# Hybrid decoder layer on 8 cores: normed tokens of tiles 1 to 3 turned by a transposing DMA of SyncE instead of TensorE transposes and a ScalarE copy

## Chip, cores and metric

The kernel runs on the 8 cores of one Trainium2 chip. Each core computes one of the 8 prompts and 16 of the 128 decoding samples, with the same program and no traffic between cores. The metric is the device time in microseconds (us) of the slowest core. The engines are named TensorE (PE, its weight loads PEld), VectorE (DVE), ScalarE (ACT), GpSimd (POOL) and SyncE (SP). SP only issues DMAs and waits; POOL issues some DMAs too.

## What is computed

One layer of a decoder on a prompt of 2048 tokens of width 1024. Cut to what matters (the sample path, with one token for each of the 128 samples, is the same with a cache):

```python
def _rmsnorm(x, g):
    y = xf * lax.rsqrt(jnp.mean(xf * xf, axis=-1, keepdims=True) + EPS) * g
def _layer(x, ...):
    xn = _rmsnorm(x, norm1_g)                        # "n1"
    z = jnp.einsum('btd,de->bte', xn, w_in)          # 1024 -> 1792
    xr, gr, q, k, v = jnp.split(z, IN_SPLITS, axis=-1)
    xc, new_conv = _causal_conv(xr, conv_buf, conv_w, conv_b)
    hs, h_last = _rglru(xc, h0, ...)                 # gated linear recurrence
    rec = hs * jax.nn.gelu(gr)
    att = _prompt_attention(q, k, v, attn_sinks)     # window of 128, 8 heads of 64
    mix = jnp.concatenate([_rmsnorm(rec, rec_norm_g), _rmsnorm(att, attn_norm_g)], axis=-1)
    h = x + jnp.einsum('bte,ed->btd', mix, w_out)
    hn = _rmsnorm(h, norm2_g)                        # "n2"
    ff = jax.nn.silu(hn @ w_gate) * (hn @ w_up)      # width 2816
    y = h + ff @ w_down
```

A final RMSNorm follows. The projections contract over the width, so the normed tokens are needed with the width on the partitions: that turning of `xn` and `hn` is what the change is about.

## The kernel before

**Tiles and stages.** A core works through 4 tiles of 512 tokens (u = 0 to 3), each of 4 blocks of 128 tokens (s = 0 to 3). Stage t (-1 to 4) runs the FFN of tile t on TensorE, and between its pieces the front of tile u = t + 1 (input projection, recurrence, attention, output projection, norm n2) and the norm n1 of tile t + 2. Stage -1 has no FFN: it converts the weights, and computes the front of tile 0 and the n1 of tiles 0 and 1. Stage 1 (`RT`) also runs the samples' FFN.

**What sets the order.** The order is written out by hand. `timetable(t)` (L143) turns the tables `STEADY` and `STARTS` (L128 to L137) into tasks that start in one of the stage's 68 slots, and slot j also holds FFN unit j (a gate or up unit of 8 matmuls for j mod 34 under 22, a down unit above). Each of the five engine programs walks the same list and issues its part of each step (`walk`, L410), in that order and with no reordering; between engines there are only semaphores. So whatever an engine waits for, all of its later steps wait behind it.

**The norm task** has five steps, one slot after another: step 0, ACT squares and sums the block (L740); step 1, POOL makes 1/sqrt (L1215, L1218); step 2, DVE writes the normed block as bf16 into `XN` (n1 L940, n2 L943), one of two buffers that all norms share in turn (`norm_slots`, L216), after the reader of what stood there; step 3, PE transposes it, 8 times 128x128, into a PSUM bank (L433); step 4, ACT copies the bank into `XT1` (for n1) or `XT2` (for n2) (L748). `XT1` and `XT2` are single buffers of 512 tokens. `XT1` is free again once the last input projection of the tile before has run ("win", "gr", 3), `XT2` once the last gate and up units of the tile before have ("up", slot 55). In the steady stages the n2 blocks start in slots 53, 55, 57, 62 and the n1 blocks in 29, 38, 48, 56; step 2 comes two slots later.

**Who reads them.** `kv` (L444) and `rg` (L466) wait for the last n1 block of a tile, and run `chunk` (L435, matmuls L441) on `XT1`. The FFN's gate and up units wait in slot 0 for the last n2 block, and run L581 on `XT2`; the down units are L610.

**PSUM.** The transposes take their bank from the same pool `MB` as the projections, the attention and the output projection; a bank is handed out by age, and who takes it waits for its last reader.

**SP's queue.** SP stores each converted FFN unit for the later stages (`store`, L1334: `wf_scr<-WF`, in stages 0 and 1), reloads units (`load`, L1330: `WF<-wf_scr`, from the end of stage 0 on), where a load waits until the unit 9 places earlier has been used and, if that one was stored, until the store has landed. It also loads the next tokens to be normed into `XSTG` (L1400), a single buffer, so each such load waits for the `XN` of the block before; the residual's tokens (L1393); and stores the results (L1379). POOL issues the loads of the unconverted units (L1290).

## Time and profile before

| | |
|---|---|
| device time, median of 3 runs | 821.61 us (820.81 to 822.81) |
| span of the profiled execution, slowest core (first to last instruction) | 818.1 us (all cores: 813.7 to 818.1) |
| PE matmul busy | 731.5 us (89%) |
| DVE, ACT, POOL busy | 456.2, 369.1, 194.5 us |
| mean granted TensorE clock, all cores | 0.957 to 0.966 of full speed |
| DMA, both queues | 40.8% (SP) and 21.9% (POOL) of the 16 engines' time |

The page comes from one execution taken by the profiler. Its own time is known as the span of 818.1 us, which goes from the first to the last instruction of its slowest core; the runs' median lies 3.5 us above that span, for what comes ahead of and behind the instructions and for the difference between executions. The views used below are the busy time of each engine in stretches (one for each stage), the list of waits (an engine, its line, and whom it waited for), the order of time of one engine in a short stretch, the chain of work that ended last, and the DMA issues with the time from issue to landing. In the order of time, a row is: start in us, duration in us, engine, line, operation, out<-in, count, and in brackets how long the engine had been idle and who ended that.

### The profile page before, as it was taken

What the parts mean: (1) busy time and instruction counts of PE and PEld (TensorE: products, weight loads), DVE (VectorE), ACT (ScalarE), POOL (GpSimd) and SP (SyncE); (2) the same over time, 40 slices, a digit from 0 to 9 for tenths busy, and PEclk for the clock granted to TensorE, in tenths of its full rate; (3) what the DMA queues carried; (4) which work ended last, traced back from release to release, by engine and by line L of the source; (5) the groups of instructions that cost most, each with busy time, mean ns of one, the idle gap of its engine ahead of it and who ended that gap; (6) DMA issues with size and microseconds to landing.
All of it is one profiled execution on the core that took longest, in us unless ns stands there. A gap on an engine that the chain in (4) does not pass through costs nothing.

```text
span 818.1 us, 14968 instructions; the slowest of 8 cores (813.7 to 818.1 us)
## 1 busy us (share of the span) xinstructions
PE 731.5 (89%) x4661; PEld 367.0 (45%) x4746; DVE 456.2 (56%) x915; ACT 369.1 (45%) x666; POOL 194.5 (24%) x376
## 2 busy tenths in 40 slices
PE   1966399988989899999898999999889999999994
PEld 1433245545435454555454555544444444444441
DVE  3698752759356464466475563485565654633333
ACT  5487644483636452365555352455734433210102
POOL 3071711233254241214162031113030010100001
PEclk9996589999899999999999999999999999999998
DMA  8996132784877998299766675465733334845542
GB/s 237 321 233 153 51 108 40 127 177 69 204 138 167 179 199 166 71 242 255 168 143 166 158 190 133 124 216 173 190 97 117 109 95 141 260 137 164 153 116 103
DMA packets 61341, 128.63 MB, mean 157 GB/s; under 512 B 7648, under 2 KB 10880, under 8 KB 61104
## 3 DMA queue, kind: packets, MB, share of 16 engines
q1 hardware_dynamic: 46432, 101.84, 40.8%
q0 software_dynamic: 14832, 25.83, 21.9%
q8 instruction: 40, 0.66, 0.3%
q14 instruction: 37, 0.30, 0.2%
HBM read 127.48 MB, written 28.12 MB: 190 GB/s over the span
## 4 chain that ended last, share of the span: by engine, by line
PE 70%; issue 7%; DVE 7%; ACT 6%; DMA 6%; POOL 2%; SPq 1%; DVEq 0%; POOLq 0%; ACTq 0%
PE FB L581 31%; PE FB L610 14%; PE MB L441 7%; PE MB L550 6%; DMA wf_scr<-WF 3%; PE FB L441 2%; DMA RES<-w_in 2%; ACT P L815 1%; DVE XC L990 1%; PE MB L433 1%; PE FB L599 1%; PE MB L520 1%; ACT L804 1%; DVE MB L1022 1%; PE MB L561 1%
## 5 line engine op out<-in xcount | busy, mean ns | idle before, releaser
L581 PE MATMUL FB<-XT,WF 128*128 128x512 bf16 x1369 | 317.5, 380 | 3.1 <-issue 0.6
L581 PEld LDWEIGHTS FB<-XT,WF 128*128 128x128 bf16 x1408 | 134.5, 98 | 159.3 <-issue 7.4
L610 PE MATMUL FB<-WF,FFT 128*128 128x512 bf16 x638 | 152.1, 384 | 3.5 <-DVE RES L1085 2.1
L847 ACT ACTIVATE TH<-FB 128x512 f32<-128x512 f32 x88 | 52.6, 598 | 167.8 <-PE FB L581 167.4
L1076 DVE SCALAR_TENSOR_TENSOR TH<-TH,FB 128x512 f32<-128x512 f32 x88 | 60.3, 685 | 119.9 <-PE FB L581 119.0
L1290 POOL DMA_DIRECT2D WF<-w_ffn x102 | 59.0, 581 | 195.9 <-PE MB L561 55.0
L610 PEld LDWEIGHTS FB<-WF,FFT 128*128 128x128 bf16 x660 | 62.2, 99 | 73.8 <-issue 8.6
L441 PE MATMUL MB<-XT,WIN 128*128 128x512 bf16 x317 | 76.7, 384 | 0.6
L1085 DVE TENSOR_TENSOR RES<-FB,RES 128x512 f32<-128x512 f32 x64 | 42.2, 690 | 60.0 <-PE FB L610 48.4
L1215 POOL TENSOR_SCALAR SM<-SM 128x1 f32<-128x1 f32 (+1 forms) x68 | 15.9, 234 | 233.7 <-ACT JUNK L740 221.4
L1078 DVE SCALAR_TENSOR_TENSOR FFT<-FB,TH 128x512 bf16<-128x512 f32 x88 | 60.9, 692 | 9.4
L815 ACT ACTIVATE P<-MB,SM 128x256 bf16<-128x256 f32 x112 | 44.1, 473 | 29.2 <-DVE SM L1022 23.2
L740 ACT ACTIVATE JUNK<-RES 128x1024 bf16<-128x1024 f32 x36 | 38.0, 1055 | 37.4 <-DVE RES L1085 25.1
L441 PEld LDWEIGHTS MB<-XT,WIN 128*128 128x128 bf16 x328 | 31.6, 99 | 35.9 <-issue 1.9
L748 ACT COPY XT<-MB 128x1024 bf16<-128x1024 bf16 x28 | 28.2, 1010 | 42.2 <-PE MB L433 42.2
L1218 POOL TENSOR_TENSOR SM<-SM,PW 128x1 f32<-128x1 f32 (+1 forms) x68 | 42.1, 620 | 10.4 <-POOL SM L1215 0.5
L1022 DVE CUSTOM_DVE_ANT_0 MB<-MB,MASK,NSINK 128x256 f32<-128x256 f32 x96 | 40.8, 486 | 2.6 <-PE MB L514 2.6
L990 DVE SCALAR_TENSOR_TENSOR XC<-XR,COLS,XC 128x512 f32<-128x512 f32 x48 | 36.1, 751 | 5.3
L1067 DVE SCALAR_TENSOR_TENSOR RES<-MB,SM,RES 128x512 f32<-128x512 f32 x28 | 20.9, 750 | 30.7 <-PE MB L550 30.7
L1266 POOL TENSOR_TENSOR SM<-SM,COLS 128x4 f32<-128x4 f32 x32 | 10.9, 342 | 97.8 <-DVE SM L1022 70.7
L433 PE MATMUL MB<-IDB,XN 128*128 128x128 bf16 (+1 forms) x232 | 19.0, 229 | 16.0 <-DVE XN L940 16.0
L1001 DVE TENSOR_TENSOR_SCAN TI<-XR,HCAR,TI 128x512 f32<-128x512 f32 x16 | 25.7, 1615 | 7.7 <-POOL TI L1241 7.6
(250 smaller groups left out, 886.5 us busy)
## 6 DMA issues: line engine op xcount, KB each, us to landing
WF<-wf_scr SPq DMA_DIRECT2D x162, 256.0 KB, 3.0
WF<-w_ffn POOLq DMA_DIRECT2D x94, 256.0 KB, 6.5
wf_scr<-WF SPq DMA_DIRECT2D x64, 256.0 KB, 6.8
RES<-xp SPq DMA_DIRECT2D x16, 512.0 KB, 8.2
y_p<-RES SPq DMA_DIRECT2D x16, 512.0 KB, 4.7
RES<-w_in SPq DMA_DIRECT2D x14, 512.0 KB, 7.4
XSTG<-xp SPq DMA_DIRECT2D x9, 512.0 KB, 8.2
RES<-w_out SPq DMA_DIRECT2D x8, 512.0 KB, 5.6
```

The costliest lines, as they stand in the source:

```text
L441: ins = e.matmul(ps[:, :], WIN[:, ch, c, :], XT1[:, c, :], start=(c == 0), stop=(c == 7))
L550: ins = e.matmul(ps[:, :], x, WOUT[:, c, dh * 512:(dh + 1) * 512], start=(c == 0), stop=(c == 7))
L581: ins = e.matmul(FB[ib][:, :], w, XT2[:, c, :], start=(c == 0), stop=(c == 7))
L610: ins = e.matmul(FB[s][:, :], FFT[:, fl * 512 + s * 128:fl * 512 + (s + 1) * 128], w, start=(fl == 0), stop=(fl == HF - 1))
L815: e.activation(P[m % 2][:, hc * 256:(hc + 1) * 256], MB.of(("sc", u, m, hc // 2))[:, (hc % 2) * 256:(hc % 2 + 1) * 256], AF.Exp, bias=SM[: ...
L847: e.activation(TH[:, f % 2, :], FB[2 * fl % 4][:, :], AF.Tanh, scale=0.5).then_inc(*done("th", t, f))
L990: e.scalar_tensor_tensor(xc[:, :], xr[:, j:j + 512], cw(j), xc[:, :], ALU.mult, ALU.add).then_inc(*done("conv", u, c, j))
L1022: e.tensor_tensor_reduce(sc, sc, MASK[:, 0, :], scale=-1.0, scalar=NSINK[:, 4 * cp + hc:4 * cp + hc + 1], op0=ALU.add, op1=ALU.min, accum_ ...
L1076: e.scalar_tensor_tensor(TH[:, f % 2, :], TH[:, f % 2, :], 1.0, FB[(2 * fl + 1) % 4][:, :], ALU.add, ALU.mult).then_inc(*done("thu", t, f))
L1078: e.scalar_tensor_tensor(FFT[:, fl * 512:(fl + 1) * 512], FB[2 * fl % 4][:, :], 0.5, TH[:, f % 2, :], ALU.mult, ALU.mult).then_inc(*done(" ...
L1085: e.tensor_tensor(x, FB[s][:, :], x, ALU.add).then_inc(*done("add", t, h, dh, s))
L1290: e.dma_start(out=WF[:, n % NW, 0:width(n)], in_=wf_d[n % UNITS, :, 0:width(n)]).then_inc(*landed(*unit_landed(n)))
```

## The change

The tables of slots stay as they are. For the norms n1 and n2 of tiles 1, 2 and 3 (`by_dma`: not of tile 0, nor of the samples), steps 3 and 4 of the norm task are gone from PE and ACT. In step 3 SP waits for `XN` and for `XT1` or `XT2` to be free, and issues one DMA that transposes the 128x1024 block of bf16 into `XT1` or `XT2`. The readers (`kv`, `rg`, the first FFN unit) wait for all four landings, each with a semaphore of its own, and the next writer of that `XN` buffer waits for the landing where it waited for PE's transposes. These are 24 blocks: 4 in stage -1, 8 in stage 0, 8 in stage 1, 4 in stage 2.

```diff
@@ helpers @@
+    def by_dma(kind, u):
+        return kind in ("n1", "n2") and u > 0
+    def turned(kind, u, s):
+        return (f"l_{kind}t{s}" if by_dma(kind, u) else "xt"), kind, u, s
+    def xn_read(kind, u, s):
+        return turned(kind, u, s) if by_dma(kind, u) else ("norm_t", kind, u, s)
@@ PE: norm, kv and rg, ffn @@
-            if k == 3 and kind not in ("f", "fs"):
+            if k == 3 and kind not in ("f", "fs") and not by_dma(kind, u):
...
-                pe.wait_ge(*after("xt", "n1", u, 3))
+                for s in range(4):
+                    pe.wait_ge(*after(*turned("n1", u, s)))
...
-                if not jj and not h:
-                    pe.wait_ge(*after("xt", "n2", t, 3))
+                for s in range(0 if jj or h else 4):
+                    pe.wait_ge(*after(*turned("n2", t, s)))
@@ ACT: norm @@
-            if k == 4 and kind not in ("f", "fs"):
+            if k == 4 and kind not in ("f", "fs") and not by_dma(kind, u):
@@ DVE: norm @@
-                dve.wait_ge(*after("norm_t", *before[n - 1]))
+                dve.wait_ge(*after(*xn_read(*before[n - 1])))
@@ SP: norm @@
+            if k == 3 and by_dma(kind, u):
+                sp.wait_ge(*after("xn", kind, u, s))
+                sp.wait_ge(*(after("win", "gr", u - 1, 3) if kind == "n1" else after("up", u - 1, NF - 1)))
+                dst = XT1 if kind == "n1" else XT2
+                e.dma_start_transpose(out=dst[:, :, s * 128:(s + 1) * 128], in_=XN[XNSLOT[(kind, u, s)]][:, :]).then_inc(*landed(*turned(kind, u, s)))
```

How the instructions stand, where the prediction speaks of them. Lines are those of each kernel's own file: L433, L441, L550, L581, L610, L1330, L1334 and L1400 of before are L445, L453, L564, L595, L624, L1342, L1346 and L1417 of the changed one.

PE at the end of stage 2 and the start of stage 3, before. `XT<-WF` with 512 columns is the FFN's gate and up; the L433 rows are the last n2 block of tile 3:

```order
L610 MATMUL FB<-WF,FFT 128x512 [waits s_wf2,s_wf3]
L610 MATMUL FB<-WF,FFT 128x512 x7
L433 MATMUL MB<-IDB,XN 128x128 [waits s_xn,s_xt]
L433 MATMUL MB<-IDB,XN 128x128 x7
L610 MATMUL FB<-WF,FFT 128x512 x8
L610 MATMUL FB<-WF,FFT 128x512 [waits s_wf4,s_wf5]
L610 MATMUL FB<-WF,FFT 128x512 x11
L581 MATMUL FB<-XT,WF 128x512 [waits s_xt,s_wf6,s_add]
```

The same place in the changed kernel:

```order
L624 MATMUL FB<-WF,FFT 128x512 [waits s_wf2,s_wf3]
L624 MATMUL FB<-WF,FFT 128x512 x15
L624 MATMUL FB<-WF,FFT 128x512 [waits s_wf4,s_wf5]
L624 MATMUL FB<-WF,FFT 128x512 x11
L595 MATMUL FB<-XT,WF 128x512 [waits s_l_n2t0,s_l_n2t1,s_l_n2t2,s_l_n2t3,s_wf6,s_add]
```

The eight transposes and their waits are gone, and the first FFN matmul of the tile waits for four DMAs in place of ACT's last copy.

SP in stage 1, slots 28 to 36, before (the names are the DMAs' destinations and sources; `s_st` and `s_wfc` are the landings of stores and loads of units):

```order
L1334 DMA wf_scr<-WF 128x1024 [waits s_wfc7]
L1330 DMA WF<-wf_scr 128x1024 [waits s_piece,s_st7]
L1334 DMA wf_scr<-WF 128x1024 [waits s_wfc0]
L1330 DMA WF<-wf_scr 128x1024 [waits s_piece,s_st0]
L1334 DMA wf_scr<-WF 128x512 [waits s_wfc2]
L1330 DMA WF<-wf_scr 128x1024 [waits s_piece,s_st2]
L1400 DMA XSTG<-xp 128x1024 [waits s_xn]
```

The same place in the changed kernel:

```order
L1346 DMA wf_scr<-WF 128x1024 [waits s_wfc7]
L1342 DMA WF<-wf_scr 128x1024 [waits s_piece,s_st7]
L1393 DMA_TRANSPOSE XT<-XN 128x8x128 [waits s_xn,s_win]
L1346 DMA wf_scr<-WF 128x1024 [waits s_wfc0]
L1342 DMA WF<-wf_scr 128x1024 [waits s_piece,s_st0]
L1346 DMA wf_scr<-WF 128x512 [waits s_wfc2]
L1342 DMA WF<-wf_scr 128x1024 [waits s_piece,s_st2]
L1417 DMA XSTG<-xp 128x1024
```

The transpose of the first n1 block of tile 3 stands ahead of two stores, two reloads and the load of the next block's tokens, and it brings the wait for `XN` forward to there.

## Rows read from the trace of the kernel before

**Rows 1.** Stretches: length, PE, PEld, DVE, ACT, POOL busy, PE clock, DMA share, GB/s.
```profile
70.00:100.00 30.00, 15.77 (x131) 9.98 (x129) 24.03 (x49) 23.21 (x46) 14.96 (x22) 0.61 0.28 92
...
132.00:326.00 194.00, 180.81 (x1112) 91.63 (x1131) 111.36 (x241) 95.87 (x174) 66.07 (x123) 0.98 0.80 154
326.00:514.00 188.00, 181.25 (x1490) 95.93 (x1516) 104.90 (x232) 91.07 (x168) 50.12 (x94) 0.99 0.70 170
514.00:691.00 177.00, 169.46 (x964) 81.95 (x981) 101.48 (x208) 81.98 (x149) 27.32 (x57) 0.99 0.47 137
```
**Rows 2.** Waits of PE from 130 us on: who waited, for whom, us, times, longest.
```profile
PE MB L520 <- ACT P L815: 6.9, 5, 3.5
PE MB L528 <- ACT PTS L828: 3.1, 2, 1.8
PE MB L537 <- ACT PTS L828: 2.4, 1, 2.4
```
**Rows 3.** PE in order of time, end of stage 0's gate and up units.
```profile
298.25 0.61 PE L433 MATMUL MB<-IDB,XN 128*128 128x128 bf16 x8
298.69 1.89 PE L581 MATMUL FB<-XT,WF 128*128 128x512 bf16 x7
300.42 0.61 PE L433 MATMUL MB<-IDB,XN 128*128 128x128 bf16 x8
```
**Rows 4.** DMA issues: operation, count, KB each, median us to landing.
```profile
WF<-wf_scr SPq DMA_DIRECT2D x162, 256.0 KB, 3.0
...
wf_scr<-WF SPq DMA_DIRECT2D x64, 256.0 KB, 6.8
```
**Rows 5.** SP's own time for one load of a unit, by its line.
```profile
L1330 SPq DMA_DIRECT2D WF<-wf_scr x170: 319/320/1804, 312.2 to 793.6; - x170
```
**Rows 6.** DVE in order of time, end of stage 0.
```profile
304.48 1.29 DVE L943 SCALAR_TENSOR_TENSOR XN<-RES,SM,GB 128x1024 bf16<-128x1024 f32 x1 [1.12 <-POOL SM L1218]
308.72 0.75 DVE L1067 SCALAR_TENSOR_TENSOR RES<-MB,SM,RES 128x512 f32<-128x512 f32 x1 [2.95 <-PE MB L550]
...
315.89 1.28 DVE L943 SCALAR_TENSOR_TENSOR XN<-RES,SM,GB 128x1024 bf16<-128x1024 f32 x1
```
**Rows 7.** DVE in order of time, end of stage 1.
```profile
488.20 1.28 DVE L943 SCALAR_TENSOR_TENSOR XN<-RES,SM,GB 128x1024 bf16<-128x1024 f32 x1
...
491.95 1.28 DVE L943 SCALAR_TENSOR_TENSOR XN<-RES,SM,GB 128x1024 bf16<-128x1024 f32 x1 [1.00 <-PE MB L433]
497.63 1.34 DVE L1085 TENSOR_TENSOR RES<-FB,RES 128x512 f32<-128x512 f32 x2 [4.40 <-PE FB L610]
...
505.14 1.28 DVE L943 SCALAR_TENSOR_TENSOR XN<-RES,SM,GB 128x1024 bf16<-128x1024 f32 x1 [1.10 <-POOL SM L1218]
```
**Rows 8.** DVE in order of time, n2 blocks 0 and 3 of tile 3, end of stage 2.
```profile
664.89 1.28 DVE L943 SCALAR_TENSOR_TENSOR XN<-RES,SM,GB 128x1024 bf16<-128x1024 f32 x1
...
682.13 1.28 DVE L943 SCALAR_TENSOR_TENSOR XN<-RES,SM,GB 128x1024 bf16<-128x1024 f32 x1
```
**Rows 9.** PE in order of time: first FFN matmuls of tiles 1, 2 and 3.
```profile
326.61 1.89 PE L581 MATMUL FB<-XT,WF 128*128 128x512 bf16 x8
...
515.82 1.89 PE L581 MATMUL FB<-XT,WF 128*128 128x512 bf16 x8
...
691.13 2.11 PE L581 MATMUL FB<-XT,WF 128*128 128x512 bf16 x8
```
**Rows 10.** The chain that ended last, stage 1: start us, us, what.
```profile
418.54 6.54 DMA wf_scr<-WF
```
**Rows 11.** ACT in order of time, stage 1.
```profile
435.00 1.06 ACT L740 ACTIVATE JUNK<-XSTG 128x1024 bf16<-128x1024 f32 x1 [1.81 <-DMA XSTG<-xp]
```
**Rows 12.** Loads of `XSTG`, by their line.
```profile
DMA to landing us min/median/max: 4.5/9.0/13.9
```
**Rows 13.** SP's load of unit 34 of stage 1, and its first use on PE.
```profile
409.75 0.32 SPq L1330 DMA_DIRECT2D WF<-wf_scr  x1
...
423.87 1.89 PE L581 MATMUL FB<-XT,WF 128*128 128x512 bf16 x8
```

More of the change, by code:

```diff
@@ L468, in rg @@
             if k == 0:
-                pe.wait_ge(*after("xt", "n1", u, 3))
+                for s in range(4):
+                    pe.wait_ge(*after(*turned("n1", u, s)))
                 chunk(XR_[a], ("xr", u, a), "xr", u, a)
@@ L740, in norm @@
                 e.activation(JUNK[0:R, :], src, AF.Square, accum_out=SM[0:R, so:so + 1]).then_inc(*done("sq", kind, u, s))
-            if k == 4 and kind not in ("f", "fs"):
+            if k == 4 and kind not in ("f", "fs") and not by_dma(kind, u):
                 act.wait_ge(*after("norm_t", kind, u, s))
                 dst = {"n1": XT1, "n2": XT2, "sn": XTS[0], "n2s": XTS[1]}[kind]
-                if kind == "n1" and u:
-                    act.wait_ge(*after("win", "gr", u - 1, 3))
                 if kind == "n2":
-                    act.wait_ge(*(after("up", u - 1, NF - 1) if u else after("xn", "n1", 1, 3)))
+                    act.wait_ge(*after("xn", "n1", 1, 3))
                 e.copy(dst[:, :, s * R:(s + 1) * R], bf(MB.of(("nt", kind, u, s))).rearrange("p (k t) -> p k t", k=8)[:, :, 0:R]).then_inc(*done("xt", kind, u, s))
```

## Prediction

> **What bounds the kernel now.** I read the busy time in stretches first (late stage -1, then stages 0, 1 and 2, in us of each engine). From 132 us on PE's matmuls fill 181 of 194 us in stage 0, 181 of 188 in stage 1 and 169 of 177 in stage 2, at 0.98 to 0.99 of the full clock; late in stage -1 they fill only 15.8 of 30 us, at 0.61 [rows 1]. So in stages 0 to 2, which hold 20 of the 24 moved blocks, what PE no longer does is worth its full time, as long as nothing makes PE wait in its place. The list of waits then says whom PE waits for from 130 us on: the three largest groups are all for ACT, 6.9 + 3.1 + 2.4 = 12.4 us, and PE's transposes waiting for `XN` are not among them [rows 2]. PE bounds this kernel; SP, DMAs and ACT count only where they hold it up.
>
> **What is removed.** Eight transposes of a block keep PE from its next matmul for 298.69 - 298.25 = 0.44 us; the 0.61 us in the row is the modelled, overlapping duration [rows 3]. 24 blocks are 10.6 us. In stage -1 the first two of tile 1's four blocks fall where PE is half idle [rows 1], and I count them at nothing: 22 x 0.44 = **9.7 us off the path**. ACT loses 24 copies; what hides them is that ACT is busy for about half of each stage [rows 1], so I count nothing. At best a third of PE's 12.4 us on ACT goes with them, 4 us [rows 2]. The transposes' PSUM bank also leaves the pool; no row shows a bank wait, so nothing.
>
> **What is added.** 24 DMAs of 256 KB on SP's queue. No row shows a transposing DMA, so its time T from issue to landing is bounded by the nearest ones, plain moves of the same 256 KB on the same queue: 3.0 us (median reload of a unit) and 6.8 us (median store) [rows 4]. I take 6 us, near the upper end, because most of the 24 fall into stages 0 and 1, where the DMA engines are busy for 0.80 and 0.70 of the time [rows 1] and where the stores are. SP's own time for one is bounded by 0.32 and 1.80 us, the median and the longest of its reloads [rows 5]; I take the longest, since the operation is another one than those. That is 24 x 1.8 = 43 us of a queue that mostly waits. Their bytes, 6.3 MB, are 5% of what the core moves, and I give them no cost of their own.
>
> What covers T, place by place:
> - *DVE.* The next writer of a buffer waits for the landing. At the end of stage 0 the DMA of n2 block 0 cannot start before the last up matmul, at 300.42 [rows 3]. At T = 6 it lands at 306.4; block 2 is written at 304.48 before, so DVE stands 1.9 us. Behind it DVE was idle for 2.95 us [rows 6]: covered up to T = 7.0. In stage 1 block 1 is written by 488.20 + 1.28 = 489.48 and lands at 495.5; block 2 was written at 491.95 and is 3.5 us late, with 4.40 us idle behind it [rows 7]: covered up to T = 6.9.
> - *Start of a tile.* The last n2 block is ready at 317.17, 506.42 and 683.41 [rows 6, 7 and 8], and the tile's first FFN matmul runs at 326.61, 515.82 and 691.13 [rows 9]: 9.4, 9.4 and 7.7 us, less 0.44 as PE comes earlier. T = 6 fits.
> - *Reloads behind a transpose in SP's queue.* The load issued at 409.75 is first used at 423.87 [rows 13]: 14 us, of which 3.0 go to its landing [rows 4]. 1.8 us more are hidden. SP's new wait for `XN` stands in the slot where PE had it, and before that slot's reloads, so it has the same 11 us of cover.
> - *Loads of `XSTG` behind a transpose.* These have no cover. In stage 1 SP goes from store to store (one landing took 6.54 us) [rows 10], and the load stands behind them in its order. ACT waited 1.81 us for that load at 435.00 [rows 11], and in that time its copy for the attention stood behind it: that is the 2.4 us wait of PE for ACT's `PTS` [rows 2]. What delays the load goes straight to PE: at least SP's 0.32 us, at most a whole landing of 6.8 us. I take 2.0 us, SP's 1.8 and a little of the data; the other loads behind a transpose, in stages 0 and 1, together 1.0 us, since ACT is late there by less. **3.0 us added.**
>
> **The sum.** -9.7 + 3.0 = -6.7 us. Against the profiled execution's own span: 818.1 - 6.7 = 811.4 us. The median of the runs stands 3.5 us above that span: 821.6 - 6.7 = 814.9, **815 us**.
>
> The Trainium skill speaks on both sides. "Advanced Engine Details and Errata", section X-Bar Transpose (TRN2), says that transposing DMAs are as fast as regular ones; by it T stays between the two rows above and the sum stands. "VectorE: DVE Perf Modes", section The three transpose paths, gives 1309 ns for a 128x128 block by DMA against 390 ns on TensorE, and advises TensorE where the result may go to PSUM. If the eight blocks of one DMA went one after another at that price, T would be an estimated 10.5 us, and the last rival below would give 863 us. TensorE's side of that rule the trace corrects: here it is 0.44 us for eight blocks [rows 3].
>
> **The rivals.**
> 1. *Quicker.* T is near 3 us and ACT's relief shows. No `XSTG` load is held by more than the issue: -9.7 + 0.6 - 4 = -13.1 at the very best; I put the case at -11, 811 us, down to 808. For it: reloads land in 3.0 us [rows 4]. Against: PE's waits on ACT are for exponentials that follow on PE and DVE, not for ACT's copies. Chance 0.12.
> 2. *Given back.* The queue is as slow for transposes as for stores, so the `XSTG` load on the path is late by a whole 6.8 us and the others by 2 us together: -9.7 + 8.8 = -0.9, 821 us. For it: `XSTG` loads already take 9.0 us in the median and up to 13.9 [rows 12], and one store in SP's chain 6.54 [rows 10]. Against: a plain move of this size costs SP 0.32 us. Chance 0.17.
> 3. *Slower: transposes go one at a time and are slow.* At the end of each stage four DMAs must follow each other before the next tile's first FFN matmul. Stage 0: from 300.42 to 326.61, 26.2 us [rows 3, 9]; stage 1: from 489.48 to 515.82, 26.3 us [rows 7, 9]; stage 2: from 664.89 + 1.28 to 691.13, 25.0 us [rows 8, 9]. If one takes T with the queue to itself, PE waits 12T - 77.5 us in all, once T is above 6.5 us or so. The sum turns from faster to slower at 12T = 77.5 + 6.7, **T = 7.0 us**. At 9.0 us, the median of the `XSTG` loads [rows 12], it is 108 - 77.5 = 30.5 us: 815 + 30.5 = 845 us. At 8 us it is 18.5: 833 us. For it: no row shows a transposing DMA, so nothing but size and queue ties T to those rows; and the DMA engines are 0.70 to 0.80 busy in two of the three stages [rows 1]. Against: both plain moves of this size stay under 7.0 us [rows 4]. Chance 0.25.
>
> That the change does nothing on PE is excluded: its rows for the 24 blocks are gone from PE's order, and PE is the bound.
>
> **How the numbers follow.** A measurement of this kernel can tell about 0.3%, 2.5 us, from no change. The forecast has 0.46 (813 to 819), rival 1 0.12, rival 2 0.17, rival 3 0.25. Faster by over 0.3% is the forecast and rival 1, 0.58; within 0.3% is rival 2, 0.17; slower is rival 3, 0.25. The range goes from 808, the low end of rival 1, to 835, which is rival 3 up to T = 8.2 us (12 x 8.2 - 77.5 = 20.9 us); above it I leave 0.14, below it 0.03.
>
> **What would show it.** Right: no matmuls of PE on `XN` after the first tile's; 24 `XT<-XN` issues on SP with a median landing of 5 to 7 us and at most 1.8 us of SP each; PE's first FFN matmul of a tile not waiting for a DMA; PE's wait for ACT behind the `XSTG` load of stage 1 at some 4.4 us instead of 2.4; the gain spread over stages 0 to 2, 3 us or so in each of 0 and 1 before what is added. Wrong: landings over 7 us, or SP held for several us by one issue, and then DVE's writes of `XN` and PE's first FFN matmul waiting for `XT<-XN`; reloads of units landing late enough for PE's FFN matmuls to wait for them. If landings stay under 7 us and the time does not fall, rival 2's wait at the `XSTG` loads must be the place.

## The result, and the profile of the changed kernel

The changed kernel takes 829.02 us (median of 4 runs, 827.11 to 830.84) against 821.21 us (4 runs, 820.38 to 822.81) of the kernel before, run beside it on the same chip. The ratio is 1.0084, 95% interval 1.0053 to 1.0115: 7 to 8 us **slower**, where 7 us faster was forecast. The profiled execution took 827.11 us; its slowest core is core 6, with a span of 825.3 us. The clocks of all cores, 0.953 to 0.969, are about those of before (0.957 to 0.966), so this is no matter of TensorE's clock. Some executions of the runs below were disturbed and are left out of the medians and ratios, and since the runs were made beside different executions of the kernel before, they are compared by ratio.

The stretches of the changed kernel, core 6 (columns as in [rows 1]: busy us and instructions by engine, granted clock, busy share of the DMA engines, GB/s):

```profile
70.00:100.00 30.00, 15.52 (x114) 8.77 (x113) 23.28 (x48) 21.98 (x45) 14.39 (x21) 0.61 0.40 106
132.00:326.00 194.00, 176.06 (x1044) 86.27 (x1043) 108.56 (x237) 86.50 (x164) 64.87 (x121) 0.97 0.82 156
326.00:514.00 188.00, 178.61 (x1426) 91.73 (x1424) 105.58 (x233) 83.86 (x160) 51.23 (x95) 0.99 0.82 180
514.00:691.00 177.00, 167.42 (x964) 79.54 (x962) 101.80 (x208) 78.44 (x144) 27.38 (x57) 0.99 0.56 144
```

PE has less to do, and is busy for less of each stretch than before (core 6 of before: 185.6 and 184.4 us in the second and third; core 4, in [rows 1]: 180.8 and 181.3). What has risen is the last share but one: the DMA engines are busy for 0.82 of stage 1 instead of 0.70, although the bytes grew by a twentieth. The transposing DMAs themselves, core 6 (SP's time of one in ns, who waited for them, and their landings in us):

```profile
L1393 SPq DMA_TRANSPOSE XT<-XN x24: 1232/1276/3373, 80.2 to 693.7; - x24
...
who waited for it (us, times):
...
  DVE XN L952: 5.8, 1
  PE FB L595: 3.0, 1
...
DMA to landing us min/median/max: 3.0/5.2/11.0
```

And the landings of their neighbours (before, in the same view: 3.0, 6.8 and 8.2 us); then their queue and the count of packets, against 61341 packets and a q1 share of 40.8% before:

```profile
WF<-wf_scr SPq DMA_DIRECT2D x162, 256.0 KB, 3.3
wf_scr<-WF SPq DMA_DIRECT2D x64, 256.0 KB, 7.4
XSTG<-xp SPq DMA_DIRECT2D x9, 512.0 KB, 8.4
...
DMA packets 86682, 134.88 MB, mean 163 GB/s; under 512 B 32992, under 2 KB 36224, under 8 KB 86448
...
q1 hardware_dynamic: 71776, 108.13, 47.1%
```

The median landing is 5.2 us, under the 6 forecast, and no neighbour's median has moved by more than 0.6 us. Over all eight cores the weight stores land after 6.9 us in the median before, and after 6.8 with the change. But 25341 more packets (1056 for each of the 24) take 47.1% x 825.3 - 40.8% x 818.1 = 55 us more of the 16 engines' time. Who waits, some of the groups on core 6 (us in total, times, longest):

```profile
POOL WF L1302 <- DMA wf_scr<-WF: 38.4, 6, 11.0
DVE XN L952 <- POOL SM L1230: 15.1, 9, 4.1
ACT JUNK L754 <- DMA XSTG<-xp: 14.0, 4, 6.7
DVE O L1070 <- POOL SM L1230: 9.5, 6, 5.0
DVE XN L955 <- DMA XT<-XN: 7.4, 4, 4.2
```

Two of these on the profiled core of before, core 4:

```profile
POOL WF L1290 <- DMA wf_scr<-WF: 30.0, 5, 9.5
ACT JUNK L740 <- DMA XSTG<-xp: 5.5, 3, 1.9
```

Over the eight cores, POOL's wait for the stores was 6.4 to 32.3 us before and is 35.5 to 54.1 now; ACT's wait for `XSTG` was 1.0 to 5.5 and is 10.0 to 16.7. PE's own list names none of it directly: a single wait of 3.0 us is for a transposing DMA (0 to 3.3 us over the cores), the others are for DVE, ACT and POOL.

**Where the time is lost.** DVE multiplies `FFT` 88 times in either kernel (L1078, now L1090). I took the start of each on every core, counted from that core's first load, and the median over the eight cores. The difference from the kernel before, in us, at five of them (the last column is the start of stage 3, after which no run moves by more than 1.0 us):

| run | start of stage 0 | middle of stage 0 | start of 1 | start of 2 | start of 3 |
|---|---|---|---|---|---|
| the change | 0.6 | -1.5 | 5.0 | 9.3 | 7.1 |
| e1, no turning | 1.6 | -0.2 | -1.7 | -7.2 | -9.3 |
| e2, plain, 2 KB pieces | 1.1 | -0.5 | 1.4 | 2.1 | 0.7 |
| e3, plain, 256 B pieces | 0.9 | 0.7 | 4.3 | 3.9 | 2.2 |
| e5, n1 a slot later | 1.9 | -0.9 | 4.9 | -0.1 | -1.1 |
| e9, behind the stores | 0.7 | 0.1 | 6.4 | 4.7 | 2.9 |
| e7, n1 alone | 1.8 | -0.8 | 7.9 | 8.2 | 7.7 |
| e8, n2 alone | 0.3 | 1.4 | 0.0 | -3.3 | -5.1 |
| e14, n1 of tile 2 alone | 0.7 | 0.9 | 7.4 | 5.3 | 5.3 |
| e17, the same, plain | -0.5 | 0.4 | 3.1 | 1.0 | 0.6 |
| e13, all but n1 of tile 2 | 0.8 | -0.9 | -1.9 | -3.3 | -4.2 |
| e15, before, half stores | 0.9 | 2.0 | 0.9 | -1.6 | -1.1 |
| e16, the change, half stores | 1.2 | -0.3 | 4.0 | 4.6 | 2.8 |

So the change gains until the middle of stage 0 (slot 34), loses 6.5 us in its second half, 4.3 in stage 1, and gains 2.2 in stage 2. Stage 2 is the one where the DMA engines are busy for half the time, and n1 is not in it. This column is of the median core; the time of a run is that of its slowest, and the two can differ.

The second half of stage 0 in more detail. Before, stretch 240 to 310 us, core 4 (with the stretch ahead of it) and then core 6:

```profile
132.00:240.00 108.00, 98.35 (x614) 51.08 (x623) 61.31 (x137) 56.69 (x100) 33.88 (x59) 0.97 0.73 136
240.00:310.00 70.00, 66.56 (x415) 32.83 (x422) 42.82 (x95) 34.96 (x68) 28.89 (x57) 1.00 0.90 174
...
240.00:310.00 70.00, 69.09 (x443) 34.23 (x440) 44.16 (x99) 34.96 (x68) 28.91 (x57) 1.00 0.92 178
```

The same stretch of the changed kernel, core 6:

```profile
240.00:310.00 70.00, 60.70 (x349) 27.96 (x349) 40.20 (x91) 29.02 (x62) 27.75 (x55) 0.98 0.93 169
```

The stage's mean of 0.80 [rows 1] had hidden a stretch at 0.90 and more. There is little room there, and after the change PE is busy for 60.7 of 70 us instead of 69.1. The chain of waits of that stretch (start, us, what) shows how a transfer reaches PE:

```profile
265.01 0.77 DVE XN L952
...
265.84 0.33 SPq L1417
...
266.22 1.31 SPq L1393
...
267.62 11.46 DMA wf_scr<-WF
...
279.61 0.54 POOL WF L1302
...
280.56 0.57 POOL SM L1230
...
281.30 0.06 DVE O L1070
...
285.49 0.61 PE MB L534 x8
```

`XN` is written, SP issues the `XSTG` load (L1417), the transpose (L1393) and then the weight stores that stand behind them; a store lands 11.46 us later; POOL, which must not overwrite that unit of `WF` before, had been waiting for it for 11.0 us, and the small operations behind that wait in POOL's order are the statistics of norms and attention (`SM`) which DVE, and then PE's `MB` matmuls, need. `XN` of the next block comes out of the same statistics, so it is a **loop**: `XN`, SP, store, POOL, `XN`.

The loop is there before the change too. The same turn on core 6 of before, where no transpose stands between the `XSTG` load and the stores:

```profile
264.75 0.77 DVE XN L940
...
265.58 0.33 SPq L1400
...
266.00 10.14 DMA wf_scr<-WF
...
276.68 0.53 POOL WF L1290
```

The store now leaves 1.8 us after the load instead of 0.4, and takes 11.46 us instead of 10.14. POOL's wait for stores alone does not make a loss: with n2 alone (e8) it is 17.3 to 49.1 us over the cores, and that kernel is faster than before. The other way in is the `XSTG` load. ACT, same core (start, us, what, and in brackets the wait before it):

```profile
258.06 1.06 ACT L754 ACTIVATE JUNK<-XSTG 128x1024 bf16<-128x1024 f32 x1 [2.65 <-DMA XSTG<-xp]
...
297.02 1.06 ACT L754 ACTIVATE JUNK<-XSTG 128x1024 bf16<-128x1024 f32 x1 [6.72 <-DMA XSTG<-xp]
```

The second of these is late by 6.72 us, and all that ACT has next in its order is late with it.

### The profile page after: what moved, and what is told of

Same layout as the page of the kernel before. It is cut to its first block, busy times and chain, and to the rows that moved or that the text cites. A ratio compares the mean times of both kernels' runs of the same rounds, so it can differ in the third digit from the quotient of the medians.

```text
span 825.3 us, 14637 instructions; the slowest of 8 cores (818.3 to 825.3 us)
## 1 busy us (share of the span) xinstructions
PE 730.5 (89%) x4554; PEld 356.8 (43%) x4554; DVE 454.8 (55%) x915; ACT 346.3 (42%) x642; POOL 193.0 (23%) x376
## 3 DMA queue, kind: packets, MB, share of 16 engines
q1 hardware_dynamic: 71776, 108.13, 47.1%
## 4 chain that ended last, share of the span: by engine, by line
PE 60%; DMA 14%; DVE 7%; issue 7%; ACT 5%; POOL 3%; SPq 2%; DVEq 0%; POOLq 0%; ACTq 0%
PE FB L595 27%; PE FB L624 12%; DMA wf_scr<-WF 9%; PE MB L453 6%; PE MB L564 4%; PE FB L453 3%; DMA XT<-XN 2%; DMA RES<-w_in 2%; PE FB L613 1%; ACT P L827 1%; DVE XC L1002 1%; PE MB L534 1%; PE FB L564 1%; ACT L816 1%; SPq L1393 1%
## 5 line engine op out<-in xcount | busy, mean ns | idle before, releaser
L595 PE MATMUL FB<-XT,WF 128*128 128x512 bf16 x1408 | 321.4, 380 | 3.5 <-DMA XT<-XN 3.0
L595 PEld LDWEIGHTS FB<-XT,WF 128*128 128x128 bf16 x1408 | 134.5, 98 | 163.2 <-issue 11.2
L624 PE MATMUL FB<-WF,FFT 128*128 128x512 bf16 x660 | 155.8, 387 | 6.4 <-DVE RES L1097 4.3
L624 PEld LDWEIGHTS FB<-WF,FFT 128*128 128x128 bf16 x660 | 62.7, 99 | 81.3 <-issue 15.7
L453 PE MATMUL MB<-XT,WIN 128*128 128x512 bf16 x312 | 74.9, 385 | 0.0
L1227 POOL TENSOR_SCALAR SM<-SM 128x1 f32<-128x1 f32 (+1 forms) x68 | 17.2, 252 | 231.9 <-ACT JUNK L754 219.3
L1090 DVE SCALAR_TENSOR_TENSOR FFT<-FB,TH 128x512 bf16<-128x512 f32 x88 | 60.9, 692 | 9.4
L453 PEld LDWEIGHTS MB<-XT,WIN 128*128 128x128 bf16 x312 | 30.1, 99 | 34.5 <-issue 1.9
L1034 DVE CUSTOM_DVE_ANT_0 MB<-MB,MASK,NSINK 128x256 f32<-128x256 f32 x96 | 40.8, 488 | 2.7 <-PE MB L528 2.7
L1278 POOL TENSOR_TENSOR SM<-SM,COLS 128x4 f32<-128x4 f32 x32 | 10.7, 334 | 98.3 <-DVE SM L1034 70.8
L453 PE MATMUL FB<-XT,WIN 128*128 128x512 bf16 x104 | 28.9, 432 | 1.4 <-DVE WIN L961 1.4
L564 PE MATMUL MB<-WOUT,REC 128*128 128x512 bf16 x112 | 28.7, 379 | 1.5 <-ACT XTS L760 1.5
```

The lines of the kernel that those rows point to most:

```text
L453: ins = e.matmul(ps[:, :], WIN[:, ch, c, :], XT1[:, c, :], start=(c == 0), stop=(c == 7))
L564: ins = e.matmul(ps[:, :], x, WOUT[:, c, dh * 512:(dh + 1) * 512], start=(c == 0), stop=(c == 7))
L595: ins = e.matmul(FB[ib][:, :], w, XT2[:, c, :], start=(c == 0), stop=(c == 7))
L624: ins = e.matmul(FB[s][:, :], FFT[:, fl * 512 + s * 128:fl * 512 + (s + 1) * 128], w, start=(fl == 0), stop=(fl == HF - 1))
L1090: e.scalar_tensor_tensor(FFT[:, fl * 512:(fl + 1) * 512], FB[2 * fl % 4][:, :], 0.5, TH[:, f % 2, :], ALU.mult, ALU.mult).then_inc(*done(" ...
```

## The experiments

Theory A: the 24 DMAs cost the DMA engines' time, where these are full. Against it stood that TensorE's part was not worth what I thought (B), that any DMA in that place costs the same (C), that only the order of `XSTG` loads and transposes matters (D, later G with the stores), that all blocks cost alike (E), and that SP's queue, not the engines, is the cost (F). A ratio is always to the kernel before, run beside it.

**e1 to e4: the removal alone, the DMA alone, and its form.** e1 leaves out the turning of the 24 blocks altogether:

```diff
-        return (f"l_{kind}t{s}" if by_dma(kind, u) else "xt"), kind, u, s
+        return ("xn" if by_dma(kind, u) else "xt"), kind, u, s
@@ SP: norm @@
-                e.dma_start_transpose(out=dst[:, :, s * 128:(s + 1) * 128], in_=XN[...][:, :])
```

> The changed kernel without its 24 transposing DMAs: the 24 blocks are left out of the turning altogether (no TensorE transposes, no ScalarE copy, no DMA; the readers wait for XN instead), so XT1 and XT2 keep old tokens from the second tile on. Theory A (the removal is worth what was forecast, and the 24 DMAs cost it back and more): 821 - 9.7 = 811 to 812 us, and q1 back at 334 us of its 16 engines. Theory B (the 0.44 us per block was never on the path, since TensorE only waits longer elsewhere): 818 us or more.

e2 and e3 put plain DMAs in the transposing ones' place, so the tokens are not turned:

```diff
-                e.dma_start_transpose(out=dst[:, :, s * 128:(s + 1) * 128], in_=XN[...][:, :])
+                e.dma_start(out=dst[:, 2 * s:2 * s + 2, :], in_=XN[...][:, :].rearrange("p (k t) -> p k t", k=2))           # e2
+                e.dma_start(out=dst[:, :, s * 128:(s + 1) * 128], in_=XN[...][:, :].rearrange("p (k t) -> p k t", k=8))     # e3
```

> Each transposing DMA becomes a plain one from the same XN buffer, of the same 256 KB, at the same place of SP's queue with the same waits, into two whole rows of XT1 or XT2 (pieces of 2 KB), so the tokens are not turned. Theory A (the cost is the DMA engines' time of the transposing form: 2.3 us of all 16 per block against some 0.9 for a plain 256 KB): q1 falls from 389 to about 355 us, ScalarE's wait for XSTG falls from 14 to 6 us, and the time is 812 to 815 us. Theory C (the cost is what any DMA in that place brings: the wait for XN at SP's head, SP's time of an issue, a landing that XN's next writer waits for): 826 to 830 us, like the change.

> As the run with plain DMAs in 2 KB pieces, but into the change's own destination, eight pieces of 256 bytes for each of 128 partitions, so 1024 pieces as the transposing DMA has packets; the tokens are not turned. Theory A1 (the engines' time comes from the number of small packets): q1 near 389 us and the time 826 to 830 us. Theory A2 (it comes from the transposing itself): q1 near 360 us and 812 to 817 us.

e4 keeps the DMAs and puts TensorE's and ACT's work back:

```diff
-            if k == 3 and kind not in ("f", "fs") and not by_dma(kind, u):
+            if k == 3 and kind not in ("f", "fs"):
@@ ACT: norm @@
+            if k == 4 and by_dma(kind, u):
+                e.copy(JUNK[:, :].rearrange("p (k t) -> p k t", k=8), ...)
```

> The changed kernel with the TensorE transposes and the ScalarE copies of the 24 blocks put back beside the DMAs (the copies go to the scratch tile JUNK, and XN's next writer waits for both). Theory A (the parts add: 9.7 us of TensorE, and DMAs that cost 17 or 18): 829 + 9.7 = 838 to 840 us. Theory B (TensorE's part was never on the path): 829 to 832 us.

| run | median us | ratio | 95% |
|---|---|---|---|
| e1, no turning | 815.50 | 0.9920 | 0.9890 to 0.9949 |
| e2, plain, 2 KB pieces | 821.32 | 0.9982 | 0.9962 to 1.0002 |
| e3, plain, 256 B pieces | 823.62 | 1.0013 | 0.9995 to 1.0031 |
| e4, both | 837.96 | 1.0191 | 1.0170 to 1.0211 |

B falls: putting PE's and ACT's work back costs 1.0191 - 1.0084 = 1.1%, 9 us. Taking it away gives 6.6 us on the slowest core and 9.3 on the median core; forecast were 9.7. (In e1 the cores spread over 11 us, 804.0 to 815.0, instead of 4.4; the slowest one falls behind in the second half of stage 0 too.) The DMAs then cost 1.0084 - 0.9920 = 1.6%, 13.5 us, where the sum had 3.0. Neither A nor C has it whole: a plain DMA of the same bytes costs 0.6%, 5.1 us, although it neither transposes nor has small pieces; pieces of 256 bytes cost 2.5 us more, and the transposing form 5.8 us more again. The three forms by SP's time of one and their landings: e2, core 6, and e3, core 0:

```profile
L1393 SPq DMA_DIRECT2D XT<-XN x24: 464/471/1324, 80.8 to 688.5; - x24
...
DMA to landing us min/median/max: 2.2/4.3/10.8
```

```profile
L1393 SPq DMA_DIRECT2D XT<-XN x24: 593/606/1186, 80.5 to 692.2; - x24
...
DMA to landing us min/median/max: 2.9/5.5/11.8
```

The transposing DMA (1276 ns of SP, 5.2 us) does not land later than the plain one in small pieces, and yet the kernel is 0.7% slower with it. Over all eight cores the medians of the landings are 4.6, 5.1 and 5.2 us (e2, e3, the change), so they hardly tell the three forms apart; the share of q1 goes with the time: 41.1% in e1, 43.5, 44.3, and 47.1 with the change. The number of packets does not: e3 has 71392 on q1, 1040 for each of the 24 against 1056 for a transposing one, and q1 takes 44.3% x 823.1 = 365 us there, not 389. So it is the transposing itself that takes the engines' time (the second of the two theories before e3), though the time of the kernel, 824 us, is above the 812 to 817 that went with it.

**e5 to e8: order, queue, and which half.** e5 issues n1's transposes a slot later, so that the next block's `XSTG` load is ahead of them:

```diff
-            if k == 3 and by_dma(kind, u):
+            if k == (4 if kind == "n1" else 3) and by_dma(kind, u):
```

> The changed kernel with the transposes of n1 issued at step 4 of the block and not at step 3, one slot later, so that in SP's queue the next block's XSTG load stands ahead of them. Theory D (the losses at the end of stages 0 and 1, some 4.6 and 2.6 us, come from XSTG loads that start and move behind a transpose): ScalarE's wait for XSTG falls from 14 to 6 or 7 us and the time from 829 to 823 to 825 us. Theory E (the engines are busy whatever the order): 828 to 830 us, the wait for XSTG stays at 12 us or more.

e6 moves the DMAs with their waits, word for word, from SP's norm to ACT's (step 3).

> The changed kernel with its 24 transposing DMAs issued from ScalarE's queue in place of SP's, at the same step. The DMA engines do the same work, and SP waits for no XN and spends no time on them; ScalarE pays for the issue, 24 times what SP pays (1.28 us median). Theory F (SP's queue is the cost: its waits for XN and its 1.3 us of an issue hold up XSTG loads and stores): 822 to 825 us. Theory A (the DMA engines' time is the cost): 828 to 832 us.

e7 and e8 change the one condition, and put back the waits of ACT's copies for the rest:

```diff
-        return kind in ("n1", "n2") and u > 0
+        return kind == "n1" and u > 0       # e7
+        return kind == "n2" and u > 0       # e8
```

> Only n1 of the tiles 1 to 3 (12 blocks) goes by transposing DMA; n2 is turned by TensorE as before. Theory D (the loss is n1's, beside the XSTG loads): 826 to 828 us, 4 to 6 above the kernel before. Theory E (every one of the 24 costs alike): 821 + 3.5 = 825 us, and n2 alone the same.

> Only n2 of the tiles 1 to 3 (12 blocks) goes by transposing DMA; n1 is turned by TensorE as before. Theory D: 820 to 823 us, since no n2 transpose stands ahead of the XSTG loads but in a slot or two of stage 0, and stage 2 gives 1.7 us back; the last blocks of a tile may make TensorE wait 1 to 2 us for the landing. Theory E: 825 us.

| run | median us | ratio | 95% |
|---|---|---|---|
| e5, n1 a slot later | 825.19 | 1.0029 | 1.0011 to 1.0047 |
| e6, on ACT's queue | 836.51 and 833.95 | 1.0141 | 1.0096 to 1.0187 |
| e7, n1 alone | 829.49 (one run) | - | - |
| e8, n2 alone | 818.97 | 0.9934 | 0.9906 to 0.9963 |

e7 has no interval, and I read it by the table of starts alone. D holds for stage 1. With the load ahead of the transpose, ACT's wait in the list of waits (core 4) is back to

```profile
ACT JUNK L754 <- DMA XSTG<-xp: 5.7, 3, 2.3
```

and stage 1 now gains 5.0 us (from 4.9 to -0.1) where it lost 4.3; the kernel with no turning gained 5.5 there. One slot of delay takes all of stage 1's cost away, and 0.55% of the time, 4.5 us. Stage 0 still loses 3.0 us against 4.4. F finds no support in the time: with SP free of the transposes the kernel is slower still. But ACT pays for the issues in this run, so it does not exclude F. It shows one thing more, since the 24 have a queue of their own there (share of the 16 engines, core 4):

```profile
q10 hardware_dynamic: 25344, 6.29, 6.1%
```

That is 6.1% x 834.9 / 24 = 2.1 us of all 16 engines for one transposing DMA; a plain one in 2 KB pieces takes (43.5% x 819.6 - 41.1% x 815.0) / 24 = 0.9 us (e2 against e1). E falls: n2 alone is a gain of 5 us, and what loses, by the one run e7 and the table, is n1.

**e9 to e12: what stands behind the transposes in SP's queue.** From stage 0 on, e9 collects the transposes of a slot and issues them behind the `XSTG` load and the store of that slot:

```diff
@@ SP: ffn @@
                 store(g)
+            turn()
             for n in reload_at(g):
```

> The changed kernel with all 24 transposing DMAs, but from stage 0 on each is issued in the same slot behind that slot's XSTG load and weight store, ahead of its reload, and not at its own place. Theory G (the loss is what stands behind a transpose in SP's queue: the XSTG load, and the store whose late landing holds up POOL and with it the norms' statistics): 819 to 822 us, and DVE's waits for statistics and ScalarE's for XSTG back near those of before. Theory A (the engines' time of the transposes alone, wherever they stand): 827 to 830 us.

e10 is e8 with n1 of tile 3 too, at step 4 (a slot later, as in e5): `return u > 0 and (kind == "n2" or (kind, u) == ("n1", 3))`.

> n2 of the tiles 1 to 3 and n1 of tile 3 (16 blocks) by transposing DMA, n1's at step 4; n1 of the tiles 1 and 2 by TensorE as before. With n2 alone the time fell by 0.66%; the run with all 24 and n1's at step 4 went through stage 1 4.6 us faster than before, the one with n2 alone 3.3 us. Theory D: n1 costs only where weight stores share the queue (stage 0), so 1 us or more below n2 alone: 816 to 818 us. Theory E (each of the blocks of n1 costs alike): 820 to 822 us.

e11 and e12 start from the kernel before. e11 adds only the waits:

```diff
+            if k == 3 and kind in ("n1", "n2") and u > 0:
+                sp.wait_ge(*after("xn", kind, u, s))
+                sp.wait_ge(*(after("win", "gr", u - 1, 3) if kind == "n1" else after("up", u - 1, NF - 1)))
```

> The kernel before with SP's two waits of the change (for XN's block, and for XT1's or XT2's readers) at the places of the 24 DMAs, but without the DMAs; nothing is left out of the computation. Theory F (SP standing at the wait for XN holds up the stores and loads behind it): 824 us or more, 3 above before. Theory G2 (the wait is short or XSTG's load waits for the same thing; what costs is the transfer): 821 to 822 us.

e12 adds only lateness:

```diff
-                task(at["n1"][s] - 3 if u else XSTG_SLOT, 1, "xstg", u + 1, s)
+                task(at["n1"][s] - 2 if u else XSTG_SLOT, 1, "xstg", u + 1, s)
```

> The kernel before with the XSTG loads of the tiles 2 and 3 issued one slot (some 2.8 us) later. This prices a late XSTG load without any transposing DMA. Theory D (its landing sets when ScalarE, and behind it attention, goes on in stages 0 and 1): 4 to 7 us slower, 825 to 828 us. Rival (there is slack behind it, and ScalarE's wait for XSTG is a symptom only): within 1 us of before.

| run | median us | ratio | 95% |
|---|---|---|---|
| e9, behind the stores | 827.87 | 1.0085 | 1.0055 to 1.0115 |
| e10, n2 and n1 of tile 3 | 817.12 | 0.9951 | 0.9934 to 0.9968 |
| e11, waits only | 821.91 | 1.0011 | 0.9996 to 1.0027 |
| e12, `XSTG` a slot late | 822.38 | 1.0015 | 1.0002 to 1.0029 |

e9 was to test G, my theory by then, that the loss is what stands behind a transpose in SP's queue. The time is as with the change, and the second half of stage 0 still loses 6.3 us (from 0.1 to 6.4). But the trace shows that e9 did not take the transposes out of the stores' way: the stores of the next slots stand behind them. Core 6 of e9, one turn of the loop after the one shown above:

```profile
280.65 2.14 SPq L1377
...
282.88 12.43 DMA wf_scr<-WF
```

e5 has the same order there. So neither run decides against G. SP's waits alone cost nothing that can be told from no change (e11). e12 costs 0.15%, 1.2 us, but prices less than it was meant to. Of tile 2's four `XSTG` loads the first leaves 12.6 us later than before, and the other three 1.0 to 2.5 us (median of eight cores), since in either kernel they wait for the `XN` of the block before. What a late load costs within the loop stays open. e10 shows that n1 in stage 1 is no longer a loss at step 4, and no gain over n2 alone either.

**e13 to e16: which blocks, and the room on the engines.** e13 (`u > 0 and (kind == "n2" or kind == "n1" and u != 2)`, n1 at step 4) and e14 (`(kind, u) == ("n1", 2)`, at step 3) split the blocks at the one place that was left, n1 of tile 2, which lies in stage 0.

> 20 blocks by transposing DMA, n1's at step 4: all but n1 of tile 2, which falls in stage 0 and is turned by TensorE as before. Theory H (only that place costs): no more than the run with 16 blocks, 0.9951 of before, and some less for 4 blocks more: 815 to 817 us. Rival (each block of n1 costs, also in stage -1): 820 us or more.

> Only the four blocks of n1 of tile 2 by transposing DMA, at step 3, all in stage 0. Theory H: stage 0 alone loses what n1 alone (12 blocks) lost in it, 6 us on the median core, and the time is 4 us or more above before: 825 to 828 us. Rival (it needs the other transposes beside it): 821 to 822 us.

e15 (from before) and e16 (from the change) halve the bytes of the weight stores; the second half of each unit is not kept, and the reload reads the first half twice, so its bytes stay:

```diff
-            e.dma_start(out=wf_s[..., 0:width(n)], in_=WF[:, n % NW, 0:width(n)])
+            e.dma_start(out=wf_s[..., 0:width(n) // 2], in_=WF[:, n % NW, 0:width(n) // 2])
```

> The kernel before with weight stores of half their bytes (the second half of each unit is not kept, and the reload reads the first half twice, with the reload's bytes as they were): the control for the next run. Any theory: 0 to 5 us below before, since TensorE bounds stages 1 and 2.

> The changed kernel with the same half stores (the second half of each unit is not kept, and the reload reads the first half twice). Theory A (the transposes cost because they share the DMA engines with the stores): the 7.8 us between the two kernels shrink to 2 or less, or turn into a gain: 813 to 819 us. Rival (the cost is landings that DVE waits for, or SP's queue, whatever else moves): 7 us or more stay between the two.

| run | median us | ratio | 95% |
|---|---|---|---|
| e13, all but n1 of tile 2 (20 blocks) | 817.38 | 0.9948 | 0.9927 to 0.9970 |
| e14, n1 of tile 2 alone (4 blocks) | 830.51 | 1.0107 | 1.0062 to 1.0152 |
| e15, before, half stores | 820.04 | 0.9983 | 0.9967 to 0.9999 |
| e16, the change, half stores | 823.86 | 1.0028 | 1.0008 to 1.0049 |

Theory H holds for the place: **four blocks of 24 lose 1.07% by themselves**, no less than all 24 together (0.84%), and the other twenty, with n1 a slot later, are a gain of 0.5%. (No run has these twenty with n1 at step 3, where the order in stage 1 costs what e5 took away.) With half of the stores' bytes gone the distance between change and before falls from 0.84% to 1.0028 - 0.9983 = 0.45%, 3.7 us. The intervals are 0.2 to 0.3% wide on either side, so this halving is rough. In the second half of stage 0 alone it hardly shows: e16 loses 4.3 us there and e15 gains 1.1, together 5.4, where the change loses 6.5. A had forecast 2 us or less, so sharing the engines with the stores' bytes is at best a part of the cause. In e16 the stretch 240 to 310 us, core 6, is still nearly full, 0.90 (0.84 in e15):

```profile
240.00:310.00 70.00, 62.30 (x372) 29.15 (x370) 41.65 (x96) 29.00 (x62) 28.54 (x55) 1.00 0.90 156
```

The loop of stage 0 in SP's timeline (start, us, issue). Before, core 6:

```profile
265.58 0.33 SPq L1400 DMA_DIRECT2D XSTG<-xp  x1
266.00 1.59 SPq L1334 DMA_DIRECT2D wf_scr<-WF  x3
281.32 0.33 SPq L1400 DMA_DIRECT2D XSTG<-xp  x1
281.74 17.86 SPq L1334 DMA_DIRECT2D wf_scr<-WF  x6
```

e14, core 6:

```profile
266.09 0.33 SPq L1419 DMA_DIRECT2D XSTG<-xp  x1
266.47 1.34 SPq L1395 DMA_TRANSPOSE XT<-XN  x1
267.91 4.08 SPq L1348 DMA_DIRECT2D wf_scr<-WF  x3
286.80 1.24 SPq L1395 DMA_TRANSPOSE XT<-XN  x1
288.09 0.57 SPq L1419 DMA_DIRECT2D XSTG<-xp  x1
288.75 1.88 SPq L1348 DMA_DIRECT2D wf_scr<-WF  x3
```

Both come to `XN` at 265.6 to 266.1 us. One turn later the `XSTG` load leaves at 281.32 before and at 288.09 in e14: one turn of the loop, with one transpose at its start and another's issue at its end, takes 22.0 instead of 15.7 us. The chain of e14 has, between these two loads:

```profile
267.91 13.71 DMA wf_scr<-WF
...
282.15 0.53 POOL WF L1304
```

The 6.3 us add up from it: the store leaves 1.4 us later behind the load (1.82 instead of 0.42), takes 3.6 us longer (13.71 instead of 10.14), and the second transpose keeps the next load back by 1.3 us.

**e17 and e18.** e17 is e14 with the plain DMA of e2 in the four places. e18 is e8 again.

> Only the four blocks of n1 of tile 2 leave TensorE, as in the run that was 1.07% above before, but each goes by a plain DMA of the same 256 KB in 2 KB pieces, so those four blocks are not turned. Theory A (the DMA engines' time counts, 0.9 us of all 16 against 2.3): 40% of the loss or less stays, 821 to 825 us. Rival (any DMA there puts a landing into the loop of SP, stores and POOL): 828 to 831 us, as with the transposing form.

> The kernel with n2 alone by transposing DMA again, in five rounds: 0.990 to 0.997 of before, 814 to 819 us, if the first measurement holds; theory E (all 24 cost alike) would put it at 821 or above.

| run | median us | ratio | 95% |
|---|---|---|---|
| e17, the four blocks, plain | 822.64 | 1.0023 | 1.0003 to 1.0044 |
| e18, n2 alone again | 818.39 | 0.9949 | 0.9928 to 0.9969 |

At this one place the same bytes by a plain DMA cost 0.23%, 2 us, and by the transposing one 1.07%, 9 us. The turns of the loop show where the runs part. From one `XN<-XSTG` of tile 2 to the next, blocks 1 to 2 and 2 to 3 (median of eight cores, us):

| run | 1 to 2 | 2 to 3 |
|---|---|---|
| before | 16.3 | 14.3 |
| e1, no turning | 16.1 | 13.8 |
| e13, all but n1 of tile 2 | 15.6 | 14.2 |
| e17, n1 of tile 2, plain | 17.9 | 15.2 |
| e14, n1 of tile 2, transposing | 19.6 | 16.0 |
| the change | 18.5 | 17.2 |
| e16, the change, half stores | 18.2 | 16.5 |
| e5, n1 a slot later | 15.6 | 18.7 |
| e9, behind the stores | 15.1 | 18.9 |
| e6, on ACT's queue | 16.0 | 14.2 |

Where no transpose stands in the loop its turns are as before. e5 and e9 have the first turn free, and the second, where a transpose is again ahead of the stores, is 4.4 and 4.6 us longer. In e6 the DMA engines do all the 24, but none stands in SP's queue, and both turns are as before; e6 loses elsewhere (DVE waits there for the transposes' landings, 10.8 to 29.4 us over the cores, against 8.1 to 16.3 with the change). That bears out G for stage 0: what lengthens the loop is a DMA ahead of the weight stores in SP's queue, and a transposing one more than a plain one. n2 alone is faster than both kernels in two measurements, 0.9934 and 0.9949; e8, e10, e13 and e18 can't be told apart by their intervals, so n2 alone, the simplest, is the version to keep.

## Why the prediction was wrong

The predicted direction was wrong. 829 us lies in the range, but that is luck: the part of the range that reaches so far was there for another mechanism.

- *What bounds the kernel.* PE does, right in stages 1 and 2. For the second half of stage 0 the reading stopped at a mean: 0.80 busy DMA engines over 194 us [rows 1] is 0.73 until 240 us and 0.90 from there to 310. In that stretch PE is tied to DMA landings by the loop above, and 6.5 of the 10.8 us that the median core loses are lost there.
- *What is removed.* 9.7 us; measured 9.3 us on the median core (e1) and 9 us by putting it back (e4). On the slowest core 6.6.
- *What is added: T.* Forecast 6 us, measured 5.2 in the median. SP's own time, 1.8, is 1.28. Both right or on the safe side. DVE's waits for landings are there (7.4 and 5.8 us) and PE waited once, 3.0 us, at a tile's start. That last term was forecast at nothing; no run takes it away alone, so its cost is not known.
- *What is added: the bytes.* **This is the step that failed**: "Their bytes, 6.3 MB, are 5% of what the core moves, and I give them no cost of their own." Plain DMAs of exactly these bytes cost 5.1 us (e2 against e1), their small pieces 2.5 us, the transposing 5.8 us. The measure was the wrong one: 5% of the bytes, but 55 us of the 16 engines, a sixth of what q1 took before. The list of what stands behind a transpose in SP's queue also has the reloads and the `XSTG` loads, but no term for the weight stores, and these close the loop. The stores as a whole do not land later; the one that a turn hangs on does. On the eight cores the store of the turn shown above lands after 10.7 us before, 11.5 with plain DMAs (e17) and 12.3 with transposing ones (e14), in the median, and it also leaves later.
- *`XSTG` loads.* The place was named right, in stage 1, and its size wrong. ACT's wait rose by 8.5 us (14.0 against 5.5), not by 3.0; taking it away (e5) gave 4.5 us. Whether "These have no cover" holds is not shown, since e12 made only one load of a tile late by a slot or more.
- *Rival 2*, given back, had the part with the `XSTG` loads (8.8 us added; 13.5 measured in all, of which e5 took away 4.5), and the last sentence of the prediction points there too. That names the place in stage 1, and not the one in stage 0. *Rival 3*, slow serial transposes at a tile's start, did not happen: T is below its threshold of 7.0 us. The 12T - 77.5 us that carried the upper half of the range was not what made the kernel slower. The slower side needed another rival, in which the stores behind the transposes, not the transposes themselves, come late.
- *Where the gain shows.* Forecast: spread over stages 0 to 2. Measured: stage 2 gains 2.2 us, as forecast (4 x 0.44 = 1.8); stage 1 only once the order is mended; stage 0 not with n1 of tile 2 in it.

The Trainium skill's "Advanced Engine Details and Errata", section X-Bar Transpose (TRN2), says that transposing DMAs are as fast as regular ones. The landings agree (5.2 us against 4.6 and 5.1 for the two plain forms, over eight cores); the time of the kernel does not: it is 1.0084 of before with the one and 0.9982 and 1.0013 with the others. The Trainium skill's "DMA: Bandwidth & Descriptors", section Specifications, has 512 bytes as the least transfer for full rate; e3 against e2 agrees, with pieces of 256 bytes landing 0.5 us later than pieces of 2 KB (5.1 against 4.6), and the kernel 0.3% slower.

**What stays open.** Why the transposing form costs 9 us at four places where the plain one costs 2 is explained in part. In the turn of core 6 shown above it adds 6.3 us, and in e17, same core, the plain one adds 3.5 (19.27 instead of 15.74 us), from the same three terms: 0.6 us of SP ahead of the store, 2.5 of its landing (12.60 us), 0.5 of SP at the end. In e6, with the transposes on ACT's queue, that store lands after 10.3 us in the median of eight cores, as before (10.7). Which of SP's time and the engines' time lengthens the landing behind a transpose is not known, as no run on SP's queue took one of the two away without the other. The packets' time also is no price to multiply by: in the change q1 grows by 2.3 us of all 16 engines for each of the 24, in e8 only by (42.6% x 821.9 - 333.8) / 12 = 1.4 for each of 12. And why a core or two falls behind the median by 4 to 8 us in the second half of stage 0, in several runs and already in e1 (4 us), is not known.

## What to carry to other kernels

Before work goes from a compute engine to the DMA engines, look at their busy share in the stretches where the new transfers start, 50 to 100 us wide, not at a stage's mean, and list everything that stands behind them in their queue. Ask for each whether a wait for its landing closes a loop back to the engine that bounds. Price a transfer by the engines' time that its own form takes, not by its bytes: of all 16 engines, 0.9 us for a plain 256 KB (e2), 1.2 in 256-byte pieces (e3), 2.3 transposing. And split such a change by place before judging it: here twenty of 24 blocks are worth 0.5%, and four ahead of the weight stores cost 1.1%.

## What was unexpected of the hardware

- A transposing DMA of a 128x1024 block of bf16 from SBUF to SBUF keeps SP for 1.23 to 1.29 us (a core's median with the change; the longest single one, in e9, 7.9) and lands after 5.2 us in the median of eight cores; a plain one of the same size keeps it for 0.47 us in 2 KB pieces and 0.61 in 256-byte pieces, and lands after 4.6 and 5.1 us.
- It makes 1056 packets where the plain one in 2 KB pieces makes 144 ((49888 - 46432) / 24) and the one in 256-byte pieces 1040. Its cost is not the packets': it takes 2.3 us of all 16 engines, the one of 1040 packets 1.2.
- Issued from ACT's queue in place of SP's, it lands after 7.1 us in the median (core 4; 5.8 to 8.0 over the cores), and its packets stand under a queue of their own, q10.
- Gains and losses of the median core and of the slowest can differ: e1 gained 9.3 and 6.6 us.
